# Stick-breaking attention in 16 wide steps instead of 32, on halves of the TensorE array

**Profile.** The page is one execution under the profiler, slowest core; times in us unless marked ns, Lnnn a source line. Parts: engine busy times, 40 slices in busy tenths (PEclk is TensorE's granted clock), DMA queues, the critical chain, the costliest instruction groups (busy, mean ns, idle before and its releaser), DMA issues. The chain is left out here.

```text
span 696.0 us, 11218 instructions; the slowest of 8 cores (670.5 to 696.0 us)
## 1 busy us (share of the span) xinstructions
PE 663.1 (95%) x4506; PEld 609.8 (88%) x4506; DVE 399.2 (57%) x729; ACT 236.4 (34%) x472; POOL 165.1 (24%) x131
## 2 busy tenths in 40 slices
PE   3999999999999999969999899999899999999996
PEld 2898878899988899959899688999888999999985
DVE  4953599999999990026876756242101144444473
ACT  5623411221112120128787645221232222321271
POOL 2012314642113640000000553300250001661150
PEclk9888878888999999989999999999888888888899
DMA  8653402313033111183333232389592559989920
GB/s 258 220 164 110 150 33 85 96 62 119 4 121 94 57 31 61 49 254 122 95 119 121 71 113 91 123 254 343 194 299 75 164 174 299 307 307 286 319 99 31
DMA packets 28564, 103.95 MB, mean 149 GB/s; under 512 B 3168, under 2 KB 3296, under 8 KB 28384
## 3 DMA queue, kind: packets, MB, share of 16 engines
q1 hardware_dynamic: 28512, 103.23, 45.9%
HBM read 102.70 MB, written 0.52 MB: 148 GB/s over the span
## 5 line engine op out<-in xcount | busy, mean ns | idle before, releaser
L1297 PE MATMUL psum<-h,w_ring 128*128 128x130 f32 (+1 forms) x704 | 94.4, 307 | 0.0
L1297 PEld LDWEIGHTS psum<-h,w_ring 128*128 128x128 f32 x704 | 94.1, 223 | 0.0
L264 PE MATMUL psum<-w_ring_low,p_h_hi 128*128 128x256 f32 x256 | 74.3, 290 | 0.0
L264 PE MATMUL psum<-p_w_hi,p_h_hi 128*128 128x256 f32 x256 | 74.2, 290 | 0.0
L264 PE MATMUL psum<-p_w_hi,p_h_lo 128*128 128x256 f32 x256 | 73.9, 289 | 0.0
L264 PE MATMUL psum<-p_h_hi,p_w_hi 128*128 128x512 f32 x144 | 60.6, 421 | 11.7 <-DVE p_h_lo L612 11.7
L264 PE MATMUL psum<-p_h_hi,w_ring_low 128*128 128x512 f32 x144 | 60.4, 419 | 0.0
L264 PE MATMUL psum<-p_h_lo,p_w_hi 128*128 128x512 f32 x144 | 60.3, 419 | 0.0
L525 POOL TENSOR_TENSOR w_ring_low<-w_ring,p_w_hi 128x1024 fp32r<-128x1024 f32 x15 | 35.8, 2395 | 98.0 <-ACT p_w_hi L392 97.9
L264 PEld LDWEIGHTS psum<-p_w_hi,p_h_lo 128*128 128x128 f32 x256 | 51.3, 201 | 0.0
L264 PEld LDWEIGHTS psum<-w_ring_low,p_h_hi 128*128 128x128 f32 x256 | 51.2, 200 | 0.0
(11 more groups left out here) (298 smaller groups left out, 1396.9 us busy)
## 6 DMA issues: line engine op xcount, KB each, us to landing
w_ring<-weights_in SPq DMA_DIRECT2D x161, 512.0 KB, 5.2
down_items<-down_in SPq DMA_DIRECT2D x22, 512.0 KB, 7.1
p_x_all<-x_all_in SPq DMA_DIRECT2D x8, 512.0 KB, 11.8
mem<-mem_in SPq DMA_DIRECT2D x1, 1024.0 KB, 11.0
x<-x_own_in SPq DMA_DIRECT2D x1, 528.0 KB, 16.2
f_gain_row<-gain_row_in SPq DMA_DIRECT2D x1, 512.0 KB, 5.6
out<-f_y SPq DMA_DIRECT2D x2, 256.0 KB, 2.1
p_key_row<-key_row_in SPq DMA_DIRECT2D x1, 256.0 KB, 18.2
```

The lines of the kernel that those rows point to most:

```text
L264: last = nc.tensor.matmul(out, lhs(a), rhs(b), start=(start and (a, b) == (0, 0)), stop=(stop and a == 1))
L1297: last = nc.tensor.matmul(psum[:, ff_bank(n), 0:width], w.tile(FIRST["FF"] + n, k), sh["h"][:, k, lo:T], start=k == 0, stop=k == KT - 1)
```

**Old kernel.**

| profiled execution, slowest core | value |
|---|---|
| its own time / span | 697.68 us / 696.0 us |
| cores' spans | 670.5 to 696.0 us |
| PE busy / DVE / ACT / POOL | 95% / 57% / 34% / 24% |
| mean granted TensorE clock, share of full speed | 0.901 |
| indexer's score passes, 128x512: starts apart | 0.26 us, 6 for each of 8 heads |
| one gate fill inside stick-breaking, 16 instructions | 1.95 us |
| stick-breaking products with the triangle, the ones and the mask, 260 columns: starts apart | 0.12 us each |
| ACT copy of 128x512 out of PSUM / of 128x260 in SBUF | 0.60 / 0.40 us |

**Reference program.**

```python
# branch A, 8 heads x 64: no softmax; weights come from a reversed cumulative sum over the keys
z = einsum('bqhd,bshd->bhqs', q, k) * scale
log_1m = where(causal, log_sigmoid(-z), 0.0)
after = cumsum(log_1m, axis=3, reverse=True) - log_1m
w = where(causal, exp(log_sigmoid(z) + after), 0.0)
y_a = einsum('bhqs,bshd->bqhd', w, v)
...
# the indexer of branch C, 8 heads x 64
idx_logits = einsum('bqhd,bsd->bqhs', q_idx, k_idx) * IDX_DIM ** -0.5
score = einsum('bqh,bqhs->bqs', w_idx * IDX_HEADS ** -0.5, relu(idx_logits))
...
# the memory's norm, 256 tokens x 1024, ahead of cross-attention
mem_n = mem * rsqrt(mean(mem * mem, axis=-1) + eps) * g
```

**Patch.**

- Stick-breaking takes two pairs at once: 16 steps (2 groups x 8 key blocks) with elementwise tiles of 128x520 (two halves x two pairs x 130) in two buffers each, instead of four (stick: three) of 128x260. One fill a step.
- The logits: per step 4 products, each of 64 rows of the array (keys and queries of one head, 130 columns), the two heads of a pair in two PSUM banks. The values: per step 4 products, each on 64 columns of the array, 130 columns moving, output on the head's own partitions.
- The order on the engines is another: one step ahead for the logits, values and weights one step behind, triangle and carry products of the step itself at its end.
- The memory's squares come from a second load of the memory, during the key and value projections; the sum over tiles, the product with ones, the root and the reciprocal are made there too. The load that is scaled later stays where it was.
- The indexer's scores: the two heads of a pair together, each pass on 64 rows of the array, interleaved; both of a pair's PSUM areas are taken at once, and then come two weight items in a row.

```diff
@@ build_projections: TensorE, scores
-            for head in range(HEADS):
-                if head % 2 == 0:
-                    pe.wait_ge(idx_lo_done, head + 2)
-                bank = pair(E_SCORE + head)
-                for half in range(2):
-                    last = three(psum[:, bank + half], lambda a: IQ[a][:, head // 2, head % 2, LOOK:A],
-                                 lambda b: IK[b][:, half * BANK:(half + 1) * BANK], True, True)
-                last.then_inc(score_sum, 1)
-                own_item(OWN_BY_HEAD[head])
+            for p in range(PAIRS):
+                pe.wait_ge(idx_lo_done, 2 * p + 2)
+                for half in range(2):
+                    for a, b in PASSES:
+                        for s in range(2):
+                            bank, rows = pair_bank(E_SCORE + 2 * p + s), slice(s * HD, s * HD + HD)
+                            if half == 0 and (a, b) == PASSES[0]:
+                                pair(E_SCORE + 2 * p + s)
+                            last = nc.tensor.matmul(psum[:, bank + half], IQ[a][rows, p, s, LOOK:A], IK[b][rows, half * BANK:(half + 1) * BANK],
+                                                    start=(a, b) == PASSES[0], stop=a == 1)
...
+                own_item(OWN_BY_HEAD[2 * p])
+                own_item(OWN_BY_HEAD[2 * p + 1])
...
@@ memory's norm, now in build_projections
+                    sp.dma_start(mem_sq[:], mem_dram).then_inc(mem_sq_in, 16)
...
+                    nc.scalar.activation(mem_sq[:], mem_sq[:], ACT.Square).then_inc(mem_sqd, 1)
...
+                if part == 0:
+                    dve.wait_ge(mem_sqd, 1)
+                    nc.vector.tensor_reduce(mem_sum[:], mem_sq[:].rearrange("p k m -> p m k"), AX.X, ALU.add).then_inc(mem_added, 1)
...
@@ build_attention: TensorE
             def logits(i):
-                out = psum[:, z_bank(i), 0:W2]
-                nc.tensor.matmul(out, sh["ident_b"][:], sh["mask_t"][:, kb].unsqueeze(1).to_broadcast([P, 2, A]), start=True, stop=True)
-                last = nc.tensor.matmul(out, sh["sb_k"][:, p, kb * P:(kb + 1) * P], sh["sb_q"][:, p].rearrange("p s q -> p (s q)"),
-                                        start=False, stop=True, skip_group_check=True)
+                if i >= 2:
+                    pe.wait_ge(stick_done, i - 1)
+                for s in range(2):
+                    nc.tensor.matmul(psum[:, z_bank(i) + s, 0:W2], sh["ident_b"][:], sh["mask_t"][:, kb].unsqueeze(1).to_broadcast([P, PER, A]),
+                                     start=True, stop=True)
+                for q in range(PER):
+                    for s in range(2):
+                        rows = slice(s * HD, s * HD + HD)
+                        last = nc.tensor.matmul(psum[:, z_bank(i) + s, q * A:(q + 1) * A], sh["sb_k"][rows, PER * g + q, kb * P:(kb + 1) * P],
+                                                sh["sb_q"][rows, PER * g + q, s], start=False, stop=True, skip_group_check=True)
...
             def sb_values(i):
-                nc.tensor.matmul(psum[:, sb_bank(p), 0:W2], sh["sb_v"][:, kb, p * P:(p + 1) * P], weight[:, i % 4],
-                                 start=i % KB == 0, stop=i % KB == KB - 1).then_inc(sb_done, 1)
+                for q in range(PER):
+                    for s in range(2):
+                        cols = slice((PER * g + q) * P + s * HD, (PER * g + q) * P + s * HD + HD)
+                        last = nc.tensor.matmul(psum[s * HD:(s + 1) * HD, SB_OUT, q * A:(q + 1) * A], sh["sb_v"][:, kb, cols],
+                                                weight[:, i % 2, s, q * A:(q + 1) * A], start=i % KB == 0 and q == 0, stop=i % KB == KB - 1,
+                                                skip_group_check=True)
...
-            pe.wait_ge(mem_added, 1)
-            nc.tensor.matmul(psum[:, MEM_BANK, 0:MEM], sh["ones"][:], mem_rstd[:], start=True, stop=True).then_inc(mem_sum, 1)
             pe.wait_ge(sh["keys_scaled"], 2 * PAIRS)
...
+            logits(0)
+            for t in range(STEPS + 1):
+                if t < STEPS:
+                    fill(FILL_FIRST + t)
+                if t + 1 < STEPS:
+                    logits(t + 1)
+                if t:
+                    sb_values(t - 1)
+                if t < STEPS:
+                    subtract_later(t)
@@ build_attention: ScalarE
-            for t in range(STEPS + 3):
+            for t in range(STEPS + 1):
                 if t < STEPS:
                     soft_logs(t)
-                if 1 <= t <= STEPS:
-                    soften(t - 1)
-                if t >= 3:
-                    weigh(t - 3)
+                if t:
+                    weigh(t - 1)
+                if t < STEPS:
+                    soften(t)
@@ build_attention: VectorE
+            for t in range(STEPS + 1):
+                if t > KB and t % KB == 1:
+                    sticks_out(t // KB - 1)
+                if t:
+                    subtract_blocks(t - 1)
                 if t < STEPS:
+                    add_block(t)
                     softplus(t)
-                if 1 <= t <= STEPS:
-                    low_half(t - 1)
-                    add_block(t - 1)
-                if t >= 2:
-                    subtract_blocks(t - 2)
...
+                    fill_done(FILL_FIRST + t)
+                    low_half(t)
```

More of the change, by code:

```diff
@@ L378, in _ @@
                     own_item(item)
+                if (name, i) == ("DK", 2):
+                    pe.wait_ge(row_out, 1)
+                    pe.wait_ge(mem_added, 1)
+                    nc.tensor.matmul(psum[:, SUM, 0:MEM], sh["ones"][:], mem_sum[:], start=True, stop=True).then_inc(mem_summed, 1)
             for i in range(EARLY_GATES):
@@ L798, in build_attention @@
     W2 = 2 * A
+    PER = 2
     B0 = 48272
[L800 to L807, removed]
+    size = at("a_size", B0, [P, 2, 2, W2])
+    log1 = at("a_log1", B0 + 4 * W2, [P, 2, 2, W2])
+    soft = at("a_soft", B0 + 8 * W2, [P, 2, 2, W2])
+    soft_hi = at("a_soft_hi", B0 + 12 * W2, [P, 2, 2, W2], F32R)
+    soft_lo = at("a_soft_lo", 18528, [P, 2, 2, W2], F32R)
+    stick = at("a_stick", 16224, [P, 2, 2, W2])
+    later = at("a_later", 17264, [P, 2, 2, W2])
+    weight = at("a_weight", B0 - 4 * W2 - 24, [P, 2, 2, W2])
     p_buf = at("a_p_buf", 16224, [P, 2, S])
@@ L824, in build_attention @@
     halo_out = sem("halo_out")
-    mem_added = sem("mem_added")
-    mem_in = sh["mem_in"]
-    mem_sqd, mem_sum, mem_root, mem_inverted, mem_h = (sem(n) for n in ("mem_sqd", "mem_sum", "mem_root", "mem_inverted", "mem_h"))
+    mem_in, mem_h = sh["mem_in"], sem("mem_h")
     fill_out = sem("fill_out")
@@ L848, in z_bank, with z @@
     def z_bank(i):
[L849 to L855, removed]
+        return 2 + 2 * (i % 2)
+    def z(i):
+        return psum[:, z_bank(i):z_bank(i) + 2, 0:W2]
+    SB_OUT, CARRY = 1, 6
+    TURN, OUT = 6, 0
     def job_bank(j, half):
-        return 2 + 2 * ((j - 1) % 2) + half if j else half
+        return 2 + 2 * ((j - 1) % 2) + half if j else TURN + half
     def job_banks(j):
@@ L913, in carry @@
[L913 to L920, removed]
+                carries = (i + 1) % KB > 0
@@ new lines, in subtract_later @@
+                for part, (ready, soft_part) in enumerate(((hi_done, soft_hi), (lo_done, soft_lo))):
+                    pe.wait_ge(ready, i + 1)
+                    for s in range(2):
+                        last = nc.tensor.matmul(psum[:, z_bank(i) + s, 0:W2], sh["minus_later"][:], soft_part[:, i % 2, s], start=False, stop=True,
+                                                skip_group_check=True)
+                    if part:
+                        last.then_inc(tri_done, 1)
+                    if carries:
+                        if part == 0 and carried(i):
+                            pe.wait_ge(later_done, carried(i))
+                        for s in range(2):
+                            last = nc.tensor.matmul(psum[:, CARRY + s, 0:W2], sh["minus_ones"][:], soft_part[:, i % 2, s], start=part == 0, stop=part == 1,
+                                                    skip_group_check=True)
+                        if part:
+                            last.then_inc(carry_done, 1)
@@ L922, in sb_values @@
             def sb_values(i):
-                p, kb = place(i)
-                if i % KB == 0 and p >= 2:
-                    pe.wait_ge(ya_done, 2 * (p - 1))
+                g, kb = place(i)
+                if i % KB == 0 and g:
+                    pe.wait_ge(ya_done, g)
                 elif i == 0:
@@ L929, in sb_values @@
                 pe.wait_ge(weight_done, i + 1)
-                nc.tensor.matmul(psum[:, sb_bank(p), 0:W2], sh["sb_v"][:, kb, p * P:(p + 1) * P], weight[:, i % 4],
-                                 start=i % KB == 0, stop=i % KB == KB - 1).then_inc(sb_done, 1)
+                for q in range(PER):
+                    for s in range(2):
+                        cols = slice((PER * g + q) * P + s * HD, (PER * g + q) * P + s * HD + HD)
```

(42 more changed lines are left out.)

124 lines of the change are left out of this document (60 added, 64 removed).

**Outcome.** Change in run time: -1.3%.

The changed kernel took 682.32 us (median of 4 runs, 680.84 to 684.97) against 691.82 us beside it: 0.9867 of the time before, 95% interval 0.9838 to 0.9895, so 9.5 us or 1.3% faster. The profiled execution of it has a span of 681.3 us on its slowest core, against 696.0 us for the profiled one of before, which was 6 us above its own median. So the two traces differ by more (14.7 us) than the two kernels do; between the traces the mean over the eight cores is used, 686.9 and 675.4 us. In the runs further down, most executions of either kernel had some cores at a lower granted clock than the rest, so their totals are medians over all executions and carry no interval.

The account below looks back on a forecast made before the run. TensorE was taken to bound all three touched places; 7 (stick-breaking) + 8 (memory sum) + 6 (scores) = 21 us, less 3 for clock and hand-overs, gave 674 us, range 666 to 685.

Parts of the forecast that it names:

- TensorE bounds all three places: Scores, memory sum and stick-breaking: TensorE busy all through scores and 73.97 of 75.00 us of stick-breaking, idling 5.9 us between.
- The chain through ScalarE, VectorE and the two buffers: Rival in stick-breaking: this chain sets the step at 5.9 us, stage about 97 us, kernel 699 us; no separate chance given.
- Memory sum, 5.9 us of idling and 2 us at a low clock: Between scores and stick-breaking: both losses go, a matmul of half a microsecond is added; counted as 8 us.
- Scores, 6 us: Indexer scores: 6 passes of 0.26 us a head, 8 heads, are 12.5 us; row halves side by side save half.
- Stick-breaking, about 70 us forecast: 16 wide steps of 4.2 us and a longer drain make about 70 us, 6 to 8 us gained.
- A wide step needs 4.1 us of TensorE against 4.7: Stick-breaking: fill 1.95, mask 0.24, logits and values 0.48 each, triangle and carry 0.96, against two old steps.
- In place of 0.4 us: Stick-breaking: array halves save about 0.4 us a wide step on logits and 0.4 on values, some 13 us over 16.
- the drain: End of the wide steps: a longer drain, without its own figure, inside the about 70 us for stick-breaking.
- 3 us taken off for a clock granted lower: Whole kernel: 3 us deducted from the 21 us sum for a possibly lower clock in a denser run and imperfect hand-overs.

**Why the prediction was right in direction and too large in size.**

Forecast was 674 us, 17.7 us faster, with a range of 666 to 685; measured was 682.32 us, 9.5 us faster. The range held it, the gain was about half.

What makes the kernel faster is less TensorE time and less TensorE idling in three stages, all of them bound by TensorE: means of the cores went from 32.5 to 27.9 us in the scores, from 15.6 to 10.4 us where the memory sum stood, and from 78.5 to 72.8 us in stick-breaking, 15.5 us in all. With one part of the change undone at a time, the mean core lost 4.2 us by the scores and 3.8 by the memory sum, and with 32 steps in place of the 16 wide ones cores with the full clock lost 4.1. (The kernel's own time, which is the slowest core's, moved by 6.4, 6.7 and 4.3 us; these do not add up to the whole, as the clock differs from core to core.) The scores and the memory sum carry most of it: without the wide steps the kernel was still 12.1 us faster than before.

- **That TensorE bounds all three places:** right. With the logits alone put back on the full array, the wide step grew from 4.40 to 4.63 us and the kernel by 3.6 us. The chain through ScalarE, VectorE and the two buffers, the rival that would have made it 699 us, is covered at the measured step.
- **Memory sum, 5.9 us of idling and 2 us at a low clock:** the total came out, 7.4 against 8, but in part by luck, since its two terms are not these. The idle time was 5.9 us on the slowest core and 4.2 us on average, and with the sum's own product the stage fell by 5.2 us. A further 2.2 us went from the 32 steps, which took 78.5 us before and 76.3 without the memory work in front. They were not the low clock: on the one core that kept the full clock through them, the steps took 78.4 us too. They were ScalarE's table load of 1.28 us ahead of the first step, for which TensorE waited 1.22 us, and VectorE's reciprocal of 1.74 us, which made a step 0.9 us longer.
- **Scores, 6 us:** mis-sized. Halves do run side by side, but a pair with its two weight items took 6.34 us where two heads with theirs took 7.50: 1.16 us less instead of the 1.56 that six passes of 0.26 us are. The missing part is lost at the borders between score products and weight items. Four pairs make 4.6 us, and the stage fell by that; undone, it cost 4.1 in the stage and 4.2 us on the mean core.
- **Stick-breaking, about 70 us forecast, 6 to 8 us gained beyond the memory's share:** this is the step of the sum that failed. It took 72.8 us, and against the 76.3 of the 32 steps without the memory work 3.5 to 3.7 us were gained. "A wide step needs 4.1 us of TensorE against 4.7": it took 4.40 against 4.74. The logits took 0.64 and the values 0.60 us, not 0.48 each, the mask 0.32, not 0.24, and the triangle and carry 1.06, not 0.96; the fill took 1.78 us by its starts, where the sum had 1.95, its duration. The weight loader idles 0.21 us where the array goes to halves and 0.17 us where it comes back. In place of 0.4 us the halves saved 0.23 on the logits. And the drain was hardly priced: TensorE waits 0.23 and 1.46 us at the end of the wide steps; filling the latter pause took 2.0 us off. How much of the gain is the values on halves and how much the wide tiles and the other order was not measured.
- **3 us taken off for a clock granted lower "in a denser run", and for hand-overs:** too small, and the loss that was seen is not in the dense steps, whose clock was 1.00, but behind them. In the measured pair, the unchanged sparse attention was 1.8 us longer and the unchanged rest 2.4 us. The first has a visible start: at the drain of the wide pipeline the clock fell to the lower level twice on four of eight cores, and sparse attention took 65.0 instead of 61.1 us there. With 32 steps this happened on none of 24 cores, with wide steps as the change has them on 4, 4, 4, 2, 1 and 0 of the 8 cores in six profiled executions (with and without the other parts of the change), and it fell once on 0, 3, 1, 1, 2 and 0 further cores, which cost about 1 us or less. The wide drain makes it possible, but the same 1.46 us pause was there on the cores where the clock held; what decides between them stays open. The growth of the rest, 2.4 us, was seen once, against one trace of before, and is not shown to come from the change.

So the same change was worth 9.5 us of the slowest core's time in the measured pair, and 12.6 and 16.6 us in two later groups of executions, whose granted clocks differed. The last, where no clock fell in the drain of the profiled execution, is near the 17.7 forecast, but that is the clock's doing: on the cores that kept the full clock, the change was worth 14.3 us there.

**What to carry to other kernels.**

Price a product on array halves by its whole block: two halves run side by side, but each block pays for going into the mode and out of it (here the weight loader idled 0.21 and 0.17 us), so put as much work as possible into one visit. A wider software pipeline with fewer buffers ends in a longer drain; keep independent products for it, which was worth 2.0 us here, and count the clock that may be lost behind it, 3.9 us on the cores where that happened. Work that is moved off a pause takes its table load and its slow elementwise instruction with it: here these were 2.2 us that no idle stretch of TensorE showed. Before a gain of 1% is booked, look at the stages that the change doesn't touch: here one of them differed by 19 us between two cores of one execution.

**What the runs showed of the hardware that was not expected.**

The granted clock of about 0.81 comes and goes in pairs of cores. In one execution of the changed kernel, the stretch from 80 to 180 us of the span (dense products, the same code on every core) on cores 0, 3, 4 and 6:

```profile
80.00:180.00 100.00, 100.00 (x701) 92.03 (x700) 97.44 (x113) 22.09 (x38) 34.79 (x31) 1.00 0.29 90
...
80.00:180.00 100.00, 100.00 (x603) 92.11 (x602) 97.39 (x112) 18.99 (x32) 36.25 (x31) 0.81 0.24 70
80.00:180.00 100.00, 100.00 (x606) 92.31 (x605) 97.51 (x110) 18.98 (x31) 35.02 (x31) 0.81 0.21 69
...
80.00:180.00 100.00, 100.00 (x700) 92.04 (x700) 97.44 (x113) 22.18 (x38) 34.84 (x31) 1.00 0.29 90
```

Cores 0, 1, 6 and 7 stood at 1.00 and did about 700 products in the 100 us, cores 2 to 5 at 0.80 or 0.81 and did 592 to 606. For the projections that is 194.9 us against 211 to 212 us. In the first two traces, of before and of after, all eight cores were at 0.80 or 0.81 there; with the wide steps alone it was cores 0 to 3. The 0.81 is not a mean of stretches at 1.2 and at 2.4 GHz: on core 2, six stretches of 10 us between 80 and 180 us had 0.81 each. The Trainium skill, "TensorE: Matmul & The Clock Gate", section Seeing it yourself, tells of a peak-current limiter that takes a whole die to 13/16 of the clock. The level agrees with the 0.81 of the rows; that it takes the whole die does not hold in this execution, since two cores of each die were at 1.00 beside two at 0.81, and the measurement decides.
